# Reordering the first slots of a two-layer decoder step: taps, tables, scales and weight loads

### What does this kernel compute?

```python
def recurrent_layer(x, ...):                      # layer 0
    u = rmsnorm(x, g)
    xb, gate = jnp.split(u @ w_in, 2, axis=-1)
    xc = causal_conv(xb, conv_buf, conv_w, conv_b)          # 4 taps
    r = sigmoid(blockdiag(xc, w_r) + b_r); ig = sigmoid(blockdiag(xc, w_i) + b_i)
    a = exp(-8 * r * softplus(-lam))
    h_t = a_t * h_{t-1} + sqrt(1 - a_t**2) * ig_t * xc_t    # scan over the rows
    return x + (h * silu(gate)) @ w_out

def pool_layer(x, ...):                           # layer 1
    u = rmsnorm(x, g)
    xb, gate = jnp.split(u @ w_in, 2, axis=-1)
    pooled = windowed_mean(xb, (2, 4, 8, 16)) - xb
    z = (grouped(pooled, w_grp) + b_grp) * scale
    return x + (z * silu(gate)) @ w_out

y = rmsnorm(x, final_norm)
```

### What was edited?

On ScalarE an Exp on one column stands ahead of everything, and in slot 0 the second tap comes ahead of the squares of blocks 4 and 5. On VectorE the small table of reciprocals is built first, blocks 0 and 1 are scaled ahead of the four UT products, and in slot 0 the second tap's convolution comes ahead of UT of block 4. GpSimd scales blocks 2 and 3, and casts the first tap ahead of block 4's scale. PE transposes block 4 after the first gate product. The loads of W_out, of the second layer's weights and of the first residual rows are issued in later slots.

```diff
@@ xs_ready
-            if b < 4:
+            if b < 2:
                 e.wait_ge(dve_xs, b + 1)
+            elif b < 4:
+                e.wait_ge(pool_xs0, b - 1)
@@ pe
                 inproj(t, 0, 0)
                 inproj(t, 1, 0)
-                if t == 0:
-                    transposes(4)
...
                     lru_gates(t, 0)
+                    if t == 0:
+                        transposes(4)
                     inproj(t, 1, 1)
@@ act
-                junk = XS0[b] if b < 4 else XS[:, :]
+                junk = XS0[b] if b < 4 else XS0[2] if b == 5 else XS[:, :]
...
-                    e.wait_ge(pe_tr, b)
+                    e.wait_ge(pe_tr, 4 if b == 5 else b)
...
+            e.wait_ge(pool_init, 2)
+            e.activation(out=SETC[:, 0:1], in_=NEGH[:, 0:1], func=AF.Exp).then_inc(act_set, 1)
             for b in range(4):
                 square(b)
                 rstd(b)
...
                     conv_tap(t, 0)
-                    for b in blocks(t)[:1]:
-                        square(b)
-                        rstd(b)
+                    if t:
+                        for b in blocks(t):
+                            square(b)
+                            rstd(b)
                     conv_tap(t, 1)
                     if t:
                         multiplier(t - 1)
                     else:
+                        for b in blocks(t):
+                            square(b)
+                            rstd(b)
                         e.wait_ge(dve_der, 6)
-                        square(5)
-                        rstd(5)
                     tanhs(t, 0)
@@ dve
+            e.wait_ge(pool_init, 2)
+            for g, w in enumerate(POOL_W):
...
+                e.reciprocal(out=RC[:, g, :], in_=RC[:, g, :]).then_inc(dve_rc, 1)
             scale_first(0)
             e.wait_ge(dve_vt, 1)
-            ut(0)
-            for b in range(1, 4):
-                scale_first(b)
-                if b > 1:
-                    ut(b - 1)
-            ut(3)
+            scale_first(1)
+            for b in range(4):
+                ut(b)
...
                     conv(t, 0)
+                    conv(t, 1)
                     if t == 0:
                         ut(4)
-                    conv(t, 1)
@@ pool
             def scale(b):
+                if b == 5:
+                    e.wait_ge(pe_tr, 5)
...
+            for b in range(2, 4):
+                e.wait_ge(act_rs, 2 * b + 2)
+                e.tensor_scalar(out=XS0[b], in0=XN0[b][:, :], scalar1=SS[:, b:b + 1], scalar2=0.0,
+                                op0=ALU.mult, op1=ALU.add).then_inc(pool_xs0, 1)
             first_weights(0)
...
                 if t == 0:
+                    cast(t, 0)
                     scale(4)
-                    cast(t, 0)
                     cast(t, 1)
...
-                if t == 0:
-                    w_out_dma(0, 0)
-                    w_out_dma(0, 1)
-                elif t == 2:
-                    w_in_dma(1, 0, 0)
-                    w_in_dma(1, 0, 1)
-                elif t == 3:
-                    w_in_dma(1, 1, 0)
-                    w_in_dma(1, 1, 1)
-                elif t == 4:
+                if t in (1, 2):
+                    w_out_dma(0, t - 1)
+                elif 4 <= t < 8:
+                    w_in_dma(1, (t - 4) // 2, t % 2)
+                elif t == 8:
                     e.dma_start(out=W_grp[:], in_=b_w_grp...).then_inc(ld_wgrp, 16)
-                elif t == 5:
-                    w_out_dma(1, 0)
-                    w_out_dma(1, 1)
+                elif t in (9, 10):
+                    w_out_dma(1, t - 9)
@@ sp
-                if t < 4:
-                    load_xr(t)
+                if 3 <= t < 7:
+                    load_xr(t - 3)
```

More of the change, by code:

```diff
@@ L102, in build_program @@
         NEGH = sb("NEGH", [128, 1], F32)
+        SETC = sb("SETC", [128, 1], F32)
         ST = sb("ST", [128, NCH, 19], F32)
@@ L203, in build_program @@
         act_ea = sem("act_ea")
+        act_set = sem("act_set")
         act_ln = sem("act_ln")
@@ L237, in build_program @@
         pool_cast = sem("pool_cast")
+        pool_xs0 = sem("pool_xs0")
         pool_xs = sem("pool_xs")
@@ L957, in dve @@
                 e.memset(EXT[ci][:, 0:16], 0.0).then_inc(dve_z, 1)
+            e.wait_ge(pool_init, 2)
+            for g, w in enumerate(POOL_W):
+                e.tensor_copy(out=RC[:, g, :], in_=IOTI).then_inc(dve_rc, 1)
+                e.wait_ge(dve_rc, 3 * g + 1)
+                e.tensor_scalar(out=RC[:, g, :], in0=RC[:, g, :], scalar1=float(w), scalar2=None, op0=ALU.min).then_inc(dve_rc, 1)
+                e.wait_ge(dve_rc, 3 * g + 2)
+                e.reciprocal(out=RC[:, g, :], in_=RC[:, g, :]).then_inc(dve_rc, 1)
             e.wait_ge(pe_vec, 1)
@@ L976, in dve @@
             e.tensor_scalar(out=K1, in0=K1, scalar1=-4.0, scalar2=None, op0=ALU.mult).then_inc(dve_der, 1)
[L977 to L983, removed]
             for t in range(2 * NP):
@@ L1225, in load_xr @@
                 if o < 2:
-                    e.wait_ge(dve_xs, 3 + o)
+                    e.wait_ge(pool_xs0, 1 + o)
                 elif o < 4:
```

### Where does the old version spend its time?

The page is one execution under the profiler, slowest core; times in us unless marked ns, Lnnn a source line. Parts: engine busy times, 40 slices in busy tenths (PEclk is TensorE's granted clock), DMA queues, the critical chain, the costliest instruction groups (busy, mean ns, idle before and its releaser), DMA issues.

```text
span 507.4 us, 8291 instructions; the slowest of 8 cores (501.8 to 507.4 us)
## 1 busy us (share of the span) xinstructions
PE 419.4 (83%) x2271; PEld 197.4 (39%) x2312; DVE 395.4 (78%) x501; ACT 307.4 (61%) x452; POOL 246.5 (49%) x305
## 2 busy tenths in 40 slices
PE   1667577798888888798878899989979999999990
PEld 1322233344333434343333364434435464444440
DVE  2857959999999999999979746867876775787655
ACT  5359789989888988889863343425725433433322
POOL 0455868866777777544476321323431631332121
PEclk9978798799999999999999999999989999999996
DMA  7999999978752333333213433622303322322185
GB/s 234 244 178 229 195 206 166 181 157 118 200 180 101 124 126 126 124 126 124 92 69 114 142 127 113 215 84 83 124 3 125 105 84 84 105 83 85 41 282 202
DMA packets 30868, 69.77 MB, mean 137 GB/s; under 512 B 2435, under 2 KB 15747, under 8 KB 30806
## 3 DMA queue, kind: packets, MB, share of 16 engines
q1 hardware_dynamic: 19350, 57.17, 33.1%
q0 software_dynamic: 11472, 12.06, 17.3%
HBM read 63.64 MB, written 18.36 MB: 162 GB/s over the span
## 4 chain that ended last, share of the span: by engine, by line
PE 42%; DVE 19%; issue 12%; ACT 11%; DMA 6%; POOL 5%; SPq 3%; DVEq 1%; ACTq 0%; POOLq 0%; another core or an unknown queue 0%
PE PG L303 12%; PE PO L470 10%; PE PA L303 9%; DVE WK L732 5%; DMA XN<-x_p 4%; ACT L552 3%; DVE WK L758 3%; POOL HG L1082 3%; PE PR L328 3%; PE PO L276 2%; DVE WK L796 2%; DVE ST L765 2%; PE PG L380 2%; ACT WK L553 2%; PE PG L373 1%
## 5 line engine op out<-in xcount | busy, mean ns | idle before, releaser
L303 PE MATMUL PG<-UT,W_in 128*128 128x512 bf16 x507 | 125.6, 396 | 12.7 <-DMA W_in<-a_w_in 5.5
L303 PE MATMUL PA<-UT,W_in 128*128 128x512 bf16 x495 | 118.1, 388 | 2.7 <-DVE UT L716 1.6
L470 PE MATMUL PO<-W_out,HG 128*128 128x512 bf16 x452 | 103.1, 379 | 6.8 <-POOL HG L1082 5.6
L543 ACT ACTIVATE WK<-PG 128x1024 f32<-128x1024 f32 x32 | 32.8, 1025 | 95.3 <-PE PG L303 90.0
L303 PEld LDWEIGHTS PG<-UT,W_in 128*128 128x128 bf16 x512 | 51.1, 101 | 78.7 <-issue 23.8
L732 DVE SCALAR_TENSOR_TENSOR WK<-PA,VT,WK 128x511 f32<-128x511 f32 (+2 forms) x96 | 71.6, 746 | 11.5 <-ACT WK L534 4.5
L303 PEld LDWEIGHTS PA<-UT,W_in 128*128 128x128 bf16 x512 | 49.9, 100 | 58.5 <-issue 6.8
L470 PEld LDWEIGHTS PO<-W_out,HG 128*128 128x128 bf16 x464 | 44.2, 98 | 60.9 <-issue 11.2
L1114 POOL COPY ST<-EXT 128x15 f32<-128x15 f32 x32 | 12.0, 380 | 111.9 <-ACT EXT L574 111.9
L716 DVE TENSOR_TENSOR UT<-PO,VT 128x1024 bf16<-128x1024 bf16 x30 | 36.4, 1212 | 32.2 <-PE PO L276 32.2
L1082 POOL TENSOR_TENSOR HG<-WK 128x1024 bf16<-128x1024 f32 x16 | 37.6, 2353 | 30.9 <-DVE WK L758 30.9
(11 more groups left out here) (174 smaller groups left out, 647.5 us busy)
## 6 DMA issues: line engine op xcount, KB each, us to landing
XR<-x_p SPq DMA_DIRECT2D x34, 512.0 KB, 5.2
XN<-x_p SPq DMA_DIRECT2D x30, 512.0 KB, 4.4
x_p<-XR SPq DMA_DIRECT2D x16, 512.0 KB, 2.9
y_p<-XR SPq DMA_DIRECT2D x16, 512.0 KB, 2.9
W_in<-b_w_in POOLq DMA_DIRECT2D x4, 1024.0 KB, 16.6
W_in<-a_w_in POOLq DMA_DIRECT2D x2, 1024.0 KB, 29.5
W_out<-a_w_out POOLq DMA_DIRECT2D x2, 1024.0 KB, 34.5
W_out<-b_w_out POOLq DMA_DIRECT2D x2, 1024.0 KB, 14.8
```

What stands on the lines that cost most here:

```text
L303: last = e.matmul((PG if half else PA)[:, ci, :], lhsT=W_in[l][:, k, m * 128:(m + 1) * 128], rhs=ut[:, k, :], start=(k == 0), stop=(k == N ...
L470: last = e.matmul(bank[:, half, :], lhsT=hg[:, k, s * 128:(s + 1) * 128], rhs=W_out[l][:, k, half * 512:(half + 1) * 512], start=(k == 0), ...
L543: e.activation(out=SG[t % 2], in_=PG[:, :, :], func=AF.Silu).then_inc(act_sil, 1)
```

### What were the times without the change?

| | before |
|---|---|
| time, median of 3 | 509.46 us |
| the profiled execution: its time, span of its slowest core | 508.96 us, 507.4 us |
| busy PE, DVE, ACT, POOL | 83%, 78%, 61%, 49% |
| DMA packets' share of 16 engines, hardware and software queue | 33.1%, 17.3% |
| PE busy in 0 to 20, 20 to 42, 42 to 72 us | 5.93, 16.34, 19.93 us |
| granted clock of PE there | 1.00, 0.84, 0.83 |
| DMA share there | 0.86, 1.08, 1.06 |

### Faster or slower?

The kernel now needs 1.2% less time.

The changed kernel takes 0.9876 of the time of before, with a 95% interval of 0.9852 to 0.9901: that ratio makes 503.4 us of the median of 509.69 us before, and 503.11 and 503.20 us were measured.

A forecast was written before the change was run, and what follows sets the result against it. Transfers and a few in-order queues were taken to set the pace of the first 70 us. Gains of 3 us in slot 0 and 4 us in slot 2, less about 0.5 us for moved weight issues, gave 502.9 us, range 498.5 to 507.

The forecast's parts named there:

- Slot 2, forecast 4 us: Slot 2: last piece of a_w_in lands near 51 instead of 60.6 us, removing PE's 5.52 us stand; 4 us off.
- Slot 0, forecast 3 us: Slot 0: ScalarE's 2.55 us wait and the reciprocal table's hold go; slot 1 starts at about 35, not 38.18: 3 us.
- Slot 1, taken as undisturbed: Slot 1: its 13.4 us was taken as what a slot costs undisturbed.
- Start of slot 0, forecast 2 us and all of it swallowed: Ahead of slot 0: early table load and two scales moved to GpSimd count 2 us, all swallowed by what follows.
- Given back, forecast 0.5 us: Slots 4 to 10: weight issues moved there from slots 2, 3 and 5, unmasked, cost about 0.5 us.
- The sum: Slots 0 and 2 together: 7 us on a path through to the end, less about 0.5 us for moved weight issues.

### Why was the prediction right, and where its steps failed?

The time was right: 502.9 us were forecast, with 498.5 to 507, and 503.4 came. The terms under it were partly right.

**The main cause.** The last piece of the first layer's input weights, a_w_in, sets when slot 2 can go on, and it came late because residual rows, not needed before slot 5, shared the 16 DMA engines with it. Before, PE was released at 57.1 to 60.7 us, after a wait of 3.85 to 5.53 us on every core. With the rows moved, PE is released at 52.3 to 55.0 us: five of six cores wait 0.80 to 2.80 us, and the sixth does not wait. With the rows alone put back early, and everything else of the change kept, the time is that of before: 1.0002 (0.9989 to 1.0014). The moves of slot 0 are worth nothing without it, and add to it: the new places of the loads alone gave 0.9942, the whole change 0.9876.

**Slot 2, forecast 4 us.** The forecast took PE's wait of 5.52 us for that piece away, by a landing near 51 us. Slot 2 fell from 16.7 to 13.3 us (middle of the cores), 3.4 us. The mechanism was right, the culprit only half: the forecast named output weights and residual rows together. With the weights alone issued early again PE was still released near 54 us, and slot 3 started at 62.0 us, against 61.6 with the whole change. In the Trainium skill, "DMA: Bandwidth & Descriptors", the section "SWDGE vs HWDGE vs iDMA" says that the software and the hardware descriptors feed different internal queues of a DMA engine, which serves them in turn; and the section "Two DMAs through the same engine are not ordered" says that within one queue descriptors start in order. The traces fit both: from 40 to 54 us on core 3 the hardware queue took 38.7% of the 16 engines before and 12.9% after, and output weights queued behind the piece cost it nothing. The landing was also put too early, 51 us instead of 52.3 to 55.0. From its issue at about 26.5 us the piece took 32.1 us on core 3 before and still 26.9 us after, where the queue of the weights took 86.6% of the engines by itself. Landing, before and after (core 3, loads into the input weights; the piece is the longest):

```profile
DMA to landing us min/median/max: 8.7/17.8/32.1
```

```profile
DMA to landing us min/median/max: 9.0/16.6/26.9
```

**Slot 0, forecast 3 us.** Slot 1 started, in the middle of the cores, at 34.2 us instead of 37.4, so 3.2 us: the size was right and the reason only in part. The forecast let rows 4 and 5 bind slot 0, and counted ScalarE's wait and the reciprocal table as the whole obstacle. In the changed kernel row 4 is squared at 25.39 us and slot 1 starts only at 34.15; this is the path between (core 3, timeline, all engines):

```profile
25.70 1.75 POOL L1035 DMA_DIRECT2D W_in<-a_w_in  x2
...
27.43 0.63 POOL L1060 CAST XCB<-WK 128x512 bf16<-128x512 f32 x1
...
28.02 1.12 POOL L1106 TENSOR_SCALAR XS<-XN,SS 128x1024 bf16<-128x1024 f32 x1
...
29.43 0.95 PE L281 MATMUL PO<-IDENTB,XS 128*128 128x128 bf16 x8 [0.63 <-POOL XS L1106]
...
30.17 3.27 PE L308 MATMUL PG<-UT,W_in 128*128 128x512 bf16 x8
```

It runs through GpSimd's queue, which issues two weight loads before the cast, and through PE. What the forecast overlooked is PE's own stand for block 4: 2.68 to 5.67 us before, with the gate projection behind it. With that one move undone, block 4's transposes ahead of the gate projection again, slot 1 starts at 37.6 us and the kernel takes 506.38 us, although both taps and the tables stay early. That move alone, on top of the new loads, gives nothing either (slot 1 at 38.8 us), because then VectorE stands for block 4 (6.23 us on core 2) with the second tap's sums behind it. Taken out of all four queues, on top of the new loads, it gives slot 1 at 35.4 us instead of 37.2.

**Slot 1, taken as undisturbed.** The forecast let it cost the same before and after. Of the 3.2 us won at its start 2.2 were left at its end (slot 2 at 48.2 instead of 50.4 us). On all six cores PE stood 3.60 or 3.61 us in it for GpSimd's cast of the first tap, 3.12 or 3.13 before. On five of them ScalarE now stood for a block of rows as well, 0.21 to 3.54 us, which it did on none before. No run takes these two apart.

**Start of slot 0, forecast 2 us and all of it swallowed.** It moved from 19.1 to 18.6 us only. The reciprocal table, which the forecast counted in slot 0, did hold the first tap's sums there: before, until 24.8 to 26.8 us on six cores; after, they begin at 22.1 to 23.6 us on all. With everything ahead of slot 0 put back, slot 3 starts at 63.1 us instead of 61.6.

**Given back, forecast 0.5 us.** The forecast charged this to the weight issues that move into slots 4 to 10. Slots 3 to 15 take 182.5 us instead of 181.6, so 0.9 us are given back, but not by that mechanism as far as the runs show: with the weights alone issued early again they take 182.2 us, and with the rows alone early, the weights late, 181.6. What does cost the 0.9 us is not settled.

**The sum.** 5.3 us are won at slot 3 and 4.2 us are left at slot 16, where 7 and 6.5 us were forecast. The time fell by 6.3 us, with an interval of 5.0 to 7.5. The slots account for about 4.2 of that. The kernel with the weights early starts slot 16 at the same 244.2 us, and its ratio is 0.9918, so 4.2 us there. What makes up the rest is not settled, and that the forecast met the time so closely is partly luck.

### What carries over to other kernels?

Before speeding up a stage, look for the transfer that the next stages wait for: here 3.2 us won in slot 0 were worth nothing as long as slot 2 stood for the weights. A load belongs as late as its consumer allows when another queue's urgent load is filling the same DMA engines; behind the urgent load on the same queue it did no harm here. When several in-order queues wait for the same late block, take it out of all of them together, and test the moves jointly, since one alone can measure as nothing, as PE's did here.

### What did the runs show of the hardware?

- Small VectorE operations took longer beside GpSimd's work. On core 6 before, an operation on 128x16 elements that took 0.17 us took 1.95 us beside GpSimd's casts, and another took 1.37 us beside its load issues (timeline of the two engines alone):

```profile
21.46 2.00 POOL L1029 DMA_DIRECT2D W_in<-a_w_in  x2
21.64 0.17 DVE L981 TENSOR_SCALAR RC<-RC 128x16 f32<-128x16 f32 x1
...
22.09 1.37 DVE L979 CAST RC<-TMP 128x16 f32<-128x16 int32 x1
23.45 1.05 POOL L1156 CAST W_r<-XR 128x1024 bf16<-128x1024 f32 x1
23.57 1.95 DVE L981 TENSOR_SCALAR RC<-RC 128x16 f32<-128x16 f32 x1
24.43 1.05 POOL L1158 CAST W_i<-XR 128x1024 bf16<-128x1024 f32 x1
```

  Both ended as GpSimd did: the 1.37 us at 23.46, as its issues ended at 23.46; the 1.95 us at 25.52, as its second cast ended at 25.48. In the changed kernel the same twelve operations run at 2.26 to 5.07 us, before GpSimd has such work, and none takes more than 0.25 us (core 3).

  The Trainium skill, "SBUF — State Buffer", section "SBUF: two separate sides", says that VectorE in some modes and GpSimd share a port pair as an exclusive lock for a whole instruction. These rows fit it, and no run here isolates that port.
- A wait of PE could cost twice. All on core 3: with the rows put back early, the eight PG matmuls after a wait of 5.75 us took 3.57 us, at a granted clock of 0.50 (1.2 GHz); in the changed kernel, after a wait of 2.24 us, 1.89 us at 1.00 (2.4 GHz). With the weights early, after a wait of 2.10 us, they took 2.46 us at 0.74. Over 42 to 72 us the granted clock was 0.83 before the change and 0.92 after.
- Issuing a load takes engine time too. On core 3 after the change the first tap's sums were done at 25.79 us, and GpSimd cast them only at 27.43, behind two weight issues of 1.75 us together that stood ahead in its queue (25.70 in the rows on slot 0 above).
- The DMA engines were half empty before the awaited piece landed. On core 3 after the change the DMA share was 1.14 from 40 to 50 us and 0.48 from 51.3 to 53.6 us, yet the piece released PE only at 53.67. Why its last packets came so late stays open.
